# Two hybrid transformer blocks on one core: narrow products of TensorE cut into two column halves, 64-row products alternated between the row halves

## The chip, the cores and the metric

The kernel runs on one core of a Trainium2 chip. A core has TensorE (the matrix engine, PE below; its loads of stationary operands are shown apart, as PEld), VectorE (DVE), ScalarE (ACT), GpSimd (POOL) and SyncE (SP, which only issues transfers here). All of them run their own instruction streams and meet at semaphores. The metric is the device time of one execution in microseconds, the median of three runs.

## The reference, cut to what matters

One sequence of 256 rows of width 1024 passes through a first block (an RWKV-7 mixer with 8 heads of 64, beside a retention mixer with 8 heads, then a convolutional feed-forward part) and a second one (a Mamba-2 mixer with 32 heads of 64, a layer of window attention with 16 query heads of 64 on 4 key heads, and two gated embeddings). Everything is float32. The products that the change touches come from four places:

```python
def step(S, inp):                                   # RWKV-7, one row after the other
    r_t, k_t, v_t, w_t, kk_t, a_t = inp
    sa = jnp.einsum('bhvk,bhk->bhv', S, -kk_t)
    S = (S * w_t[:, :, None, :]
         + sa[..., None] * (kk_t * a_t)[:, :, None, :]
         + v_t[..., None] * k_t[:, :, None, :])
    y = jnp.einsum('bhvk,bhk->bhv', S, r_t)
    return S, y
...
s = jnp.einsum('bihd,bjhd->bhij', qc, kc) * decay_mask              # retention
...
y_diag = jnp.einsum('bcijg,bcijgr,bcjgrp->bcigrp', cb, decay, xdt)  # Mamba-2
...
e = jnp.exp(scores - m)                                             # window attention
probs = e / (jnp.sum(e, axis=-1, keepdims=True) + jnp.exp(sink - m))
out = jnp.einsum('bnhgqk,bnkhd->bnqhgd', probs.astype(v.dtype), vv)
```

## The kernel before

The kernel is written engine by engine: each engine has its own function, its order is the order in which the code stands, and semaphores are set by hand. The rows are held as two tiles of 128. Eight banks of PSUM, `PS[0]` to `PS[7]`, take the results of TensorE; `take(pe, key, bank)` makes PE wait until the former content of a bank has been emptied, `fill` marks the last product of a bank, and `empty` is what the reading engine (mostly DVE or ACT) reports.

Most of the work of PE is dense: 256 rows times weights that stream in as 123 units of up to 1 MB. Each weight and each row operand is split into an upper and a lower float32r part, ACT making the upper and DVE the lower one, and a product is three matmuls (`mm3`, lines 437 to 439 of the profile) that read 256 or 512 moving columns. SP issues the transfer of a unit as soon as the slot of the unit four before is free.

Between these stand the products of the mixers, in plain float32 with `mm`. One `mm` in plain float32 shows in the trace as two load-and-multiply pairs, called passes here, so 16 products appear as x32. The ones that the change touches:

- The recurrence of RWKV-7 is done in two chunks of 128 rows (`n` = 0 and 1). For each chunk PE first makes matrices of 128 by 128 per head from operands that hold two heads, one in rows 0 to 63 and one in rows 64 to 127: the products `m` (lines 653 and 654, 64 rows, 256 moving columns, heads in banks 0 to 3 in turn) and `L` (line 660, 64 rows, 128 moving columns, even heads in bank 4 after the fourth head, odd heads in bank 5 after the sixth). DVE masks the `m` of each head out of its bank in line 2147. After that come `dense` pieces on PE, an inversion by seven levels, and the blocks `rhs` (lines 700 and 703), `sa` (710) and `y` (718, 722, 723). In those last three a stationary matrix of 128 by 128 meets 64 moving columns for each of 8 heads; 700 and 718, for `n` = 1 alone, read 128 moving columns from the state `s0`.
- The scores of the retention (`scores_of`, line 740): 64 rows, 128 moving columns, first four products of even heads into bank 2, then four of odd heads into bank 3.
- Mamba-2 has four groups of 8 heads and two chunks. `diagonal(g, n)` (line 889) makes 8 products with 64 moving columns; the loop over `STEPS` places it between dense pieces (`z_piece`, `out_tile`) and the products `spread` (line 881). DVE joins the result in line 2466, and by way of several DVE and ACT steps the rows of the group are scaled in line 2485; PE transposes them then in `group_turns` (line 426).
- Window attention works through 12 units `z`. `values(z)` (line 1076) multiplies 128 by 128 pieces of the transposed exponentials with 65 moving columns (64 of the values and one of ones, which gives the sum). In the loop a dense piece comes first, then four transposes (426), then `scores(z + 2)` (lines 1057 and 1060; 1060 has 64 rows), and then `values(z)`; for the last two units there are no scores left.

Of the kernel before, what the change touches and what calls it, by code (L numbers as in the profile page):

```python
# [155 lines left out]
def build(nc, io, out, where, ncols):  # L156
    ctx = ExitStack()
    with ctx:
# [259 lines left out]
        def _(pe):  # L418
# [15 lines left out]

            def mm3(out, a, b, start, stop):

                mm(out, a[0], b[0], start=start, stop=False)  # L437
                mm(out, a[0], b[1], start=False, stop=False)  # L438
                return mm(out, a[1], b[0], start=False, stop=stop)  # L439
# [205 lines left out]
            for n in range(2):  # L645
# [3 lines left out]
                for hd in range(8):  # L649
                    p, o = hd // 2, hd % 2  # L650
                    r = slice(64 * o, 64 * o + 64)
                    ps = take(pe, ("m", n, hd), hd % 4)
                    mm(ps[:, 0:256], bt[r, p, n, :], zr[r, p, n, :], start=True, stop=True)
                    fill(mm(ps[:, 256:512], kt[r, p, n, :], zr[r, p, n, :], start=True, stop=True), ("m", n, hd))
                    if hd in (3, 5):
                        o = hd // 5
                        r = slice(64 * o, 64 * o + 64)
                        ps = take(pe, ("L", n, o), 4 + o)
                        for p in range(4):
                            last = mm(ps[:, P * p:P * p + P], zr[r, p, n, 0:P], bt[r, p, n, :], start=True, stop=True)  # L660
                        fill(last, ("L", n, o))
# [36 lines left out]
                for p in range(4):  # L698
                    if n:
                        mm(ps[:, P * p:P * p + P], zr[:, p, n, 0:P], s0[:, p, :], start=True, stop=False)  # L700
                    for o in range(2):
                        hd = 2 * p + o
                        last = mm(ps[:, 64 * hd:64 * hd + 64], mats[:, hd, 2, :], vrow[:, n, 64 * hd:64 * hd + 64],
                                  start=(n == 0), stop=(n == 0 or o == 1))
# [4 lines left out]
                for hd in range(8):  # L709
                    last = mm(ps[:, 64 * hd:64 * hd + 64], invT[:, hd, :], rhs[:, 64 * hd:64 * hd + 64],  # L710
                              start=True, stop=True)
# [4 lines left out]
                for p in range(4):  # L716
                    if n:
                        mm(ps[:, P * p:P * p + P], zr[:, p, n, P:2 * P], s0[:, p, :], start=True, stop=False)
                    for o in range(2):
                        hd = 2 * p + o  # L720
                        c = slice(64 * hd, 64 * hd + 64)
                        mm(ps[:, c], mats[:, hd, 3, :], vrow[:, n, c], start=(n == 0), stop=False)
                        last = mm(ps[:, c], mats[:, hd, 1, :], sa[:, c], start=False, stop=(n == 0 or o == 1))
# [11 lines left out]
            def scores_of(n):  # L735
                for o in range(2):
                    r = slice(64 * o, 64 * o + 64)
                    ps = take(pe, ("s", n, o), 2 + o)
                    for p in range(4):
                        last = mm(ps[:, P * p:P * p + P], kTr[r, p, P * n:P * n + P], qT[r, p, P * n:P * n + P],  # L740
                                  start=True, stop=True)
                    fill(last, ("s", n, o))
# [325 lines left out]
            def values(z):  # L1068
# [1699 lines left out]
```

How the kernel before makes its waits and increments, by code:

```python
        def part_free(eng, n):  # L356
            if n >= PARTS:
                eng.wait_ge(*unit_done[n - PARTS])
# [6 lines left out]
        def take(pe, key, bank):  # L366
            if uses[bank]:
                pe.wait_ge(psum_emptied[bank], uses[bank])
            uses[bank] += 1
            use_of[key] = (bank, uses[bank])
            return PS[bank]
# [4 lines left out]
        def full(eng, key):  # L376
            bank, n = use_of[key]
            eng.wait_ge(psum_full[bank], n)
            return PS[bank]
# [4 lines left out]
        def emptied(eng, *keys):  # L384
            for key in keys:
                bank, n = use_of[key]
                eng.wait_ge(psum_emptied[bank], n)
# [41 lines left out]
            def norm_turns(n, tiles=(0, 1)):  # L429
                for i in tiles:
                    for key, bank, k0, m in pieces(n, i):
                        pe.wait_ge(sem("rows_scaled"), 2 * (2 * n + i) + (2 if k0 + m > 4 else 1))
                        turns(key, bank, [hs[:, i, P * k:P * k + P] for k in range(k0, k0 + m)])
# [7 lines left out]
            def unit(name):  # L441
                n = index[name]
                pe.wait_ge(lowers, n + 2)
                return tiles(part(upper, PARTS, n), n), tiles(part(lower, LOADS, n), n)
# [30 lines left out]
            def first_turned(name, keys):  # L476
# [3 lines left out]
                w = tiles(part(upper, PARTS, n), n), tiles(part(lower, LOADS, n), n)  # L480
                for half in range(2):
                    pe.wait_ge(lowers, half + 1)
                    for c in range(2):
# [70 lines left out]
            def xT_ready(n, blocks):  # L554
                pe.wait_ge(sem("xT_lower_ready"), 16 * n + blocks)
```

## Time and profile before

| | |
|---|---|
| Three runs | 944.45, 944.76 and 944.95 us, median 944.76 us |
| The profiled execution, from its first to its last instruction | 943.0 us |
| PE busy with matmuls | 909.9 us, 96% of the span |
| PE loading stationary operands (overlaps the former) | 799.4 us, 85% |
| DVE, ACT, POOL busy | 685.4, 513.4 and 96.6 us |
| HBM | 144 GB/s over the span |

The profiled execution is known by its span alone; the median of the runs lies 1.8 us above it. Matmuls are pipelined, and the record of one is longer than the distance at which the next follows it, so the price of a matmul is read from starts: the start of the first of a series, the start of what comes next, and their number. A group written "128\*64 128x256" gives the rows and columns of the stationary operand and the shape of the moving one.

### The profile page before, as it was taken

The numbers are of one execution on the slowest core, as the hardware profiler recorded it, in microseconds if no ns is written. First come the engines' busy times: TensorE is split into PE (matmuls) and PEld (weight loads), VectorE is DVE, ScalarE is ACT, GpSimd is POOL, SyncE is SP. The second block draws the span as 40 slices with busy tenths as digits, with TensorE's granted clock in tenths as the row PEclk, the third lists the DMA queues.
The fourth block names the chain that finished last, engine by engine and source line by source line (L and its number), as shares of the span: only waits on it lengthen the run. The fifth ranks groups of instructions, "written<-read, shape, count | busy, mean of one in ns | idle before, by whom it ended". The sixth has DMA issues, their size and how long they took to land.

```text
span 943.0 us, 14451 instructions
## 1 busy us (share of the span) xinstructions
PE 909.9 (96%) x5705; PEld 799.4 (85%) x5705; DVE 685.4 (73%) x970; ACT 513.4 (54%) x734; POOL 96.6 (10%) x91
## 2 busy tenths in 40 slices
PE   6999999999999989999999899999999998999998
PEld 6998998988888769999988689988878786878777
DVE  6688836783878678888863667787687687776665
ACT  6863332233555366656643655766475667477543
POOL 6002421430000000000000000006320000000000
PEclk9999999999999999999999999999999999999999
DMA  9543132212465364665655544643223453632231
GB/s 307 169 148 107 59 107 62 84 46 90 159 220 178 135 220 138 201 201 179 200 201 180 178 135 140 201 160 131 90 91 129 151 178 131 205 123 90 90 110 69
DMA packets 80979, 136.63 MB, mean 145 GB/s; under 512 B 3957, under 2 KB 46545, under 8 KB 80912
## 3 DMA queue, kind: packets, MB, share of 16 engines
q1 hardware_dynamic: 78800, 131.17, 42.1%
q0 software_dynamic: 2112, 4.53, 1.5%
q8 instruction: 46, 0.75, 0.3%
q14 instruction: 21, 0.17, 0.1%
HBM read 134.64 MB, written 1.05 MB: 144 GB/s over the span
## 4 chain that ended last, share of the span: by engine, by line
PE 63%; DVE 6%; ACT 5%; issue 3%; DMA 1%; DVEq 0%; ACTq 0%
PE bank L437 18%; PE bank L439 17%; PE bank L438 17%; PE bank L426 3%; DVE lower L1861 2%; ACT upper L1297 2%; PE bank L1076 1%; PE bank L881 1%; PE bank L889 1%; PE bank L1060 1%; DVE arena L2401 1%; ACT arena L1777 1%; PE bank L684 1%; DMA loaded<-in_ffn_w_up 1%; DMA loaded<-in_ple_gate_w 1%
## 5 line engine op out<-in xcount | busy, mean ns | idle before, releaser
L1861 DVE TENSOR_TENSOR lower<-loaded,upper 128x2048 fp32r<-128x2048 f32 x122 | 279.7, 2296 | 123.6 <-ACT upper L1297 121.5
L1297 ACT ACTIVATE upper<-loaded 128x2048 fp32r<-128x2048 f32 x122 | 231.9, 1903 | 115.3 <-PE bank L439 101.5
L437 PE MATMUL bank<-xT_upper,upper 128*128 128x256 f32 (+1 forms) x664 | 187.4, 282 | 2.0 <-DVE xT_lower L1926 1.8
L438 PE MATMUL bank<-xT_lower,upper 128*128 128x256 f32 (+1 forms) x664 | 185.7, 280 | 0.0
L439 PE MATMUL bank<-xT_upper,lower 128*128 128x256 f32 (+1 forms) x664 | 185.6, 280 | 0.0
L437 PE MATMUL bank<-upper,xT_upper 128*128 128x512 f32 (+1 forms) x360 | 146.2, 406 | 4.7 <-DVE lower L1861 3.5
L439 PE MATMUL bank<-upper,xT_lower 128*128 128x512 f32 (+1 forms) x360 | 139.8, 388 | 0.0
L438 PE MATMUL bank<-lower,xT_upper 128*128 128x512 f32 (+1 forms) x360 | 139.3, 387 | 0.0
L437 PEld LDWEIGHTS bank<-xT_upper,upper 128*128 128x128 f32 (+1 forms) x664 | 125.8, 190 | 3.3 <-issue 2.7
L438 PEld LDWEIGHTS bank<-xT_lower,upper 128*128 128x128 f32 (+1 forms) x664 | 125.9, 190 | 0.1
L439 PEld LDWEIGHTS bank<-xT_upper,lower 128*128 128x128 f32 (+1 forms) x664 | 125.9, 190 | 0.1
L437 PE MATMUL bank<-upper,split_arena 128*128 128x512 f32 x296 | 121.0, 409 | 2.9 <-DVE split_arena L1926 2.1
L438 PE MATMUL bank<-lower,split_arena 128*128 128x512 f32 x296 | 117.3, 396 | 0.0
L439 PE MATMUL bank<-upper,split_arena 128*128 128x512 f32 x296 | 117.2, 396 | 0.0
L1396 ACT ACTIVATE arena<-bank 128x512 f32<-128x512 f32 (+1 forms) x91 | 51.5, 588 | 117.5 <-PE bank L672 55.3
L437 PEld LDWEIGHTS bank<-upper,xT_upper 128*128 128x128 f32 x360 | 68.1, 189 | 19.5 <-DVE lower L1861 4.8
L439 PEld LDWEIGHTS bank<-upper,xT_lower 128*128 128x128 f32 x360 | 67.7, 188 | 14.7
L438 PEld LDWEIGHTS bank<-lower,xT_upper 128*128 128x128 f32 x360 | 68.0, 189 | 12.2 <-issue 0.5
L437 PEld LDWEIGHTS bank<-upper,split_arena 128*128 128x128 f32 x296 | 56.0, 189 | 17.4 <-DVE lower L1861 2.1
L439 PEld LDWEIGHTS bank<-upper,split_arena 128*128 128x128 f32 x296 | 55.8, 189 | 13.7
L438 PEld LDWEIGHTS bank<-lower,split_arena 128*128 128x128 f32 x296 | 56.1, 189 | 12.4 <-issue 0.5
L426 PE MATMUL bank<-consts,arena 128*128 128x128 f32 (+2 forms) x333 | 49.4, 288 | 15.1 <-DMA arena<-in_norm_mix_pre 4.8
(340 smaller groups left out, 1209.4 us busy)
## 6 DMA issues: line engine op xcount, KB each, us to landing
loaded<-in_w_in SPq DMA_DIRECT2D x26, 1024.0 KB, 5.1
loaded<-in_ffn_w_up SPq DMA_DIRECT2D x22, 1024.0 KB, 5.1
loaded<-in_ssm_in_w SPq DMA_DIRECT2D x20, 1024.0 KB, 5.3
loaded<-in_ffn_w_down SPq DMA_DIRECT2D x11, 1024.0 KB, 5.0
loaded<-in_ssm_out_w SPq DMA_DIRECT2D x8, 1024.0 KB, 5.0
loaded<-in_ple_gate_w SPq DMA_DIRECT2D x8, 1024.0 KB, 5.1
loaded<-in_attn_in_w SPq DMA_DIRECT2D x8, 1024.0 KB, 5.2
loaded<-in_w_branch_ret SPq DMA_DIRECT2D x4, 1024.0 KB, 5.0
```

What stands on the lines that cost most here:

```text
L426: last = pe.transpose(ps[0:n, j * P:j * P + m], a, ident[0:m, 0:m])
L437: mm(out, a[0], b[0], start=start, stop=False)
L438: mm(out, a[0], b[1], start=False, stop=False)
L439: return mm(out, a[1], b[0], start=False, stop=stop)
L684: last = mm(ps[:, P * e:P * e + P], a[:, hd, :], b[:, hd, :], start=True, stop=True)
L881: last = mm(ps[:, P * e:P * e + P], later[:, z % 2, e, :], const("incl"), start=True, stop=True)
L889: last = mm(ps[:, 64 * e:64 * e + 64], wT[:, n, e, :], xd[:, n, 64 * hd:64 * hd + 64], start=True, stop=True)
L1060: last = mm(ps[:, w * e:w * e + w], aqT[r, u, nh * gh * n + e, P * n:P * n + P], akT[r, u, 0:w], start=False, stop=(e == nh - 1))
L1076: last = mm(ps[:, 65 * e:65 * e + 65], aeT[:, z % 2, P * (kt_ * e + s):P * (kt_ * e + s) + P], vv[:, s, 2 * u + o, :], start=(s == 0), sto ...
L1297: A(part(upper, PARTS, n), part(loaded, LOADS, n), ACT.Copy).then_inc(uppers, 1)
L1396: empty(A(dst, ps[0:part_, 0:w], func), key)
L1861: TT(part(lower, LOADS, n), part(loaded, LOADS, n), part(upper, PARTS, n).bitcast(F32), sub) \
```

## The change

A new helper `halves` replaces `mm` for the products of `rhs`, `sa`, `y`, `diagonal` and `values`. It cuts the 128 stationary columns into two sets of 64, each of which reads the same moving columns and writes its own half of the partitions of the bank. The products that have 64 rows (`m`, `L` and the scores of the retention) are issued alternately for rows 0 to 63 and rows 64 to 127, which belong to two banks; for `m` this means that both banks of a pair of heads are waited for before the first product of the pair, and both sets of `L` now stand after the fourth head. No value is computed otherwise than before.

```diff
+            def halves(ps, c, a, b, start, stop):
+
+                mm(ps[0:64, c], a[:, 0:64], b, start=start, stop=stop)
+                return mm(ps[64:P, c], a[:, 64:P], b, start=start, stop=stop)
...
-                for hd in range(8):
-                    p, o = hd // 2, hd % 2
-                    r = slice(64 * o, 64 * o + 64)
-                    ps = take(pe, ("m", n, hd), hd % 4)
-                    mm(ps[:, 0:256], bt[r, p, n, :], zr[r, p, n, :], start=True, stop=True)
-                    fill(mm(ps[:, 256:512], kt[r, p, n, :], zr[r, p, n, :], start=True, stop=True), ("m", n, hd))
-                    if hd in (3, 5):
...
+                rows_ = (slice(0, 64), slice(64, P))
+                for p in range(4):
+                    mps = [take(pe, ("m", n, 2 * p + o), (2 * p + o) % 4) for o in range(2)]
+                    for o in range(2):
+                        mm(mps[o][:, 0:256], bt[rows_[o], p, n, :], zr[rows_[o], p, n, :], start=True, stop=True)
+                    for o in range(2):
+                        fill(mm(mps[o][:, 256:512], kt[rows_[o], p, n, :], zr[rows_[o], p, n, :], start=True, stop=True),
+                             ("m", n, 2 * p + o))
+                    if p == 1:
+                        lps = [take(pe, ("L", n, o), 4 + o) for o in range(2)]
...
-                        mm(ps[:, P * p:P * p + P], zr[:, p, n, 0:P], s0[:, p, :], start=True, stop=False)
+                        halves(ps, slice(P * p, P * p + P), zr[:, p, n, 0:P], s0[:, p, :], True, False)
...
-                    last = mm(ps[:, 64 * hd:64 * hd + 64], invT[:, hd, :], rhs[:, 64 * hd:64 * hd + 64],
-                              start=True, stop=True)
+                    c = slice(64 * hd, 64 * hd + 64)
+                    last = halves(ps, c, invT[:, hd, :], rhs[:, c], True, True)
...
-                        mm(ps[:, c], mats[:, hd, 3, :], vrow[:, n, c], start=(n == 0), stop=False)
-                        last = mm(ps[:, c], mats[:, hd, 1, :], sa[:, c], start=False, stop=(n == 0 or o == 1))
+                        halves(ps, c, mats[:, hd, 3, :], vrow[:, n, c], n == 0, False)
+                        last = halves(ps, c, mats[:, hd, 1, :], sa[:, c], False, n == 0 or o == 1)
...
-                for o in range(2):
-                    r = slice(64 * o, 64 * o + 64)
-                    ps = take(pe, ("s", n, o), 2 + o)
-                    for p in range(4):
-                        last = mm(ps[:, P * p:P * p + P], kTr[r, p, P * n:P * n + P], qT[r, p, P * n:P * n + P],
+                ps = [take(pe, ("s", n, o), 2 + o) for o in range(2)]
+                for p in range(4):
+                    for o in range(2):
+                        r = slice(64 * o, 64 * o + 64)
+                        last = mm(ps[o][:, P * p:P * p + P], kTr[r, p, P * n:P * n + P], qT[r, p, P * n:P * n + P],
...
-                    last = mm(ps[:, 64 * e:64 * e + 64], wT[:, n, e, :], xd[:, n, 64 * hd:64 * hd + 64],
-                              start=True, stop=True)
+                    last = halves(ps, slice(64 * e, 64 * e + 64), wT[:, n, e, :], xd[:, n, 64 * hd:64 * hd + 64], True, True)
...
-                        last = mm(ps[:, 65 * e:65 * e + 65], aeT[:, z % 2, P * (kt_ * e + s):P * (kt_ * e + s) + P],
-                                  vv[:, s, 2 * u + o, :], start=(s == 0), stop=(s == kt_ - 1))
+                        last = halves(ps, slice(65 * e, 65 * e + 65), aeT[:, z % 2, P * (kt_ * e + s):P * (kt_ * e + s) + P],
+                                      vv[:, s, 2 * u + o, :], s == 0, s == kt_ - 1)
```

Three places show how PE's order moves. The lines of the changed kernel are five higher up to the first replaced block; 437 and 438 are the two lines of `halves` there. The first place is the block `m` and `L` of one chunk, from the third head on; even banks belong to rows 0 to 63 and odd banks to rows 64 to 127. Before:

```order
L653 MATMUL bank2<-arena 128x256
L654 MATMUL bank2<-arena 128x256
L653 MATMUL bank3<-arena 128x256
L654 MATMUL bank3<-arena 128x256
L660 MATMUL bank4<-arena 128x128 x4
L653 MATMUL bank0<-arena 128x256
L654 MATMUL bank0<-arena 128x256
L653 MATMUL bank1<-arena 128x256
L654 MATMUL bank1<-arena 128x256
L660 MATMUL bank5<-arena 128x128 x4
```

And in the changed kernel:

```order
L658 MATMUL bank2<-arena 128x256
L658 MATMUL bank3<-arena 128x256
L660 MATMUL bank2<-arena 128x256
L660 MATMUL bank3<-arena 128x256
L666 MATMUL bank4<-arena 128x128
L666 MATMUL bank5<-arena 128x128
L666 MATMUL bank4<-arena 128x128
L666 MATMUL bank5<-arena 128x128
...
L658 MATMUL bank0<-arena 128x256
L658 MATMUL bank1<-arena 128x256
L660 MATMUL bank0<-arena 128x256
```

Every neighbour is now of the other row half, and the second set of `L` has moved ahead of the fifth and sixth head.

The second place is the block `sa` on PE; all blocks of `halves` look like it. Before it is eight products of 64 moving columns on all 128 columns of the array:

```order
L710 MATMUL bank5<-arena 128x64 x8
```

In the changed kernel it begins so, and goes on to 16 rows:

```order
L437 MATMUL bank5<-arena 64x64
L438 MATMUL bank5<-arena 64x64
L437 MATMUL bank5<-arena 64x64
L438 MATMUL bank5<-arena 64x64
L437 MATMUL bank5<-arena 64x64
```

Each product has become two neighbours, the first for partitions 0 to 63 of the bank, the second for 64 to 127.

The third place is the scores of the retention on PE, before:

```order
L740 MATMUL bank2<-arena 128x128 x4
L740 MATMUL bank3<-arena 128x128 x4
```

And in the changed kernel:

```order
L748 MATMUL bank2<-arena 128x128
L748 MATMUL bank3<-arena 128x128
L748 MATMUL bank2<-arena 128x128
L748 MATMUL bank3<-arena 128x128
L748 MATMUL bank2<-arena 128x128
```

Here too the row halves alternate from the first product on.

## Rows read from the trace of the kernel before

**Rows 1.** The page, part 1: span; busy us (share of it) xinstructions.

```profile
span 943.0 us, 14451 instructions
...
PE 909.9 (96%) x5705; PEld 799.4 (85%) x5705; DVE 685.4 (73%) x970; ACT 513.4 (54%) x734; POOL 96.6 (10%) x91
```

**Rows 2.** The page, part 4: the chain that ended last, by engine.

```profile
PE 63%; DVE 6%; ACT 5%; issue 3%; DMA 1%; DVEq 0%; ACTq 0%
```

**Rows 3.** Groups by shape, PE: xcount | busy us, mean ns of one | idle before.

```profile
L889 PE MATMUL bank<-arena 128*128 128x64 f32 x128 | 15.2, 272 | 0.0
L1076 PE MATMUL bank<-arena 128*128 128x65 f32 x96 | 13.3, 281 | 1.6 <-ACT arena L1396 1.4
...
L723 PE MATMUL bank<-arena 128*128 128x64 f32 x32 | 6.2, 275 | 0.0
...
L700 PE MATMUL bank<-arena 128*128 128x128 f32 x8 | 1.7, 295 | 0.0
```

**Rows 4.** PE in order of time, block `y`: start us, us, line, shape, xpasses.

```profile
142.24 0.39 PE L723 MATMUL bank<-arena 128*128 128x64 f32 x2
...
145.37 0.39 PE L723 MATMUL bank<-arena 128*128 128x64 f32 x2
...
145.87 0.39 PE L731 MATMUL bank<-arena 128*128 128x128 f32 x2
...
147.21 0.39 PE L731 MATMUL bank<-arena 128*128 128x128 f32 x2
```

**Rows 5.** Groups by shape, PEld: loads of 128 and of 32 columns.

```profile
L437 PEld LDWEIGHTS bank<-xT_upper,upper 128*128 128x128 f32 x656 | 125.0, 190 | 3.3 <-issue 2.7 <-DVE lower L1853 0.4
...
L437 PEld LDWEIGHTS bank<-xT_upper,upper 128*32 128x32 f32 x8 | 0.9, 108 | 0.1
```

**Rows 6.** The chain in order of time, 228 to 246 us: start us, us, what.

```profile
230.65 1.73 PE bank L765 x8
```

**Rows 7.** PE in order of time, block `m` of the second chunk.

```profile
149.46 0.60 PE L654 MATMUL bank<-arena 64*128 64x256 f32 x4
149.89 0.70 PE L653 MATMUL bank<-arena 64*128 64x256 f32 x4
...
150.75 1.05 PE L660 MATMUL bank<-arena 64*128 64x128 f32 x8
```

**Rows 8.** PE in order of time, end of the products on 32 columns.

```profile
591.91 0.28 PE L438 MATMUL bank<-xT_lower,upper 128*32 128x256 f32 x1
592.02 0.28 PE L439 MATMUL bank<-xT_upper,lower 128*32 128x256 f32 x1
592.14 0.28 PE L437 MATMUL bank<-xT_upper,upper 128*128 128x256 f32 x1
```

**Rows 9.** PE in order of time around the first scores of the retention.

```profile
234.51 0.39 PE L438 MATMUL bank<-lower,xT_upper 128*128 128x512 f32 x1
234.74 0.40 PE L439 MATMUL bank<-upper,xT_lower 128*128 128x512 f32 x1
235.07 1.71 PE L740 MATMUL bank<-arena 64*128 64x128 f32 x16
236.71 0.50 PE L437 MATMUL bank<-upper,xT_upper 128*128 128x512 f32 x1
237.04 0.40 PE L438 MATMUL bank<-lower,xT_upper 128*128 128x512 f32 x1
```

**Rows 10.** DVE in order of time, block `m` of the first chunk.

```profile
79.70 1.29 DVE L2147 TENSOR_TENSOR arena<-bank,consts 128x512 f32<-128x512 f32 x2 [0.24 <-PE bank L654]
```

**Rows 11.** Waits of PE: us in total, times, longest us.

```profile
PE bank L426 <- DVE arena L2485: 1.6, 2, 1.4
...
PE bank L672 <- DVE arena L2161: 0.3, 2, 0.2
```

**Rows 12.** DVE in order of time before PE's longest wait in Mamba-2.

```profile
686.35 1.29 DVE L2460 SCALAR_TENSOR_TENSOR arena<-arena,bank 128x512 f32<-128x512 f32 x2 [0.22 <-DVE split_arena L2493]
...
698.23 0.88 DVE L2485 TENSOR_SCALAR arena<-arena,small 128x512 f32<-128x512 f32 x2
```

More of the change, by code:

```diff
@@ L648, in _ @@
                     turns(("kbT", 1), 3, [bt[:, p, 0, :] for p in range(4)])
-                for hd in range(8):
-                    p, o = hd // 2, hd % 2
-                    r = slice(64 * o, 64 * o + 64)
-                    ps = take(pe, ("m", n, hd), hd % 4)
-                    mm(ps[:, 0:256], bt[r, p, n, :], zr[r, p, n, :], start=True, stop=True)
-                    fill(mm(ps[:, 256:512], kt[r, p, n, :], zr[r, p, n, :], start=True, stop=True), ("m", n, hd))
-                    if hd in (3, 5):
-                        o = hd // 5
-                        r = slice(64 * o, 64 * o + 64)
-                        ps = take(pe, ("L", n, o), 4 + o)
-                        for p in range(4):
-                            last = mm(ps[:, P * p:P * p + P], zr[r, p, n, 0:P], bt[r, p, n, :], start=True, stop=True)
-                        fill(last, ("L", n, o))
+                rows_ = (slice(0, 64), slice(64, P))
[8 more added lines that the diff above has]
+                        lps = [take(pe, ("L", n, o), 4 + o) for o in range(2)]
+                        for p4 in range(4):
+                            for o in range(2):
+                                last = mm(lps[o][:, P * p4:P * p4 + P], zr[rows_[o], p4, n, 0:P], bt[rows_[o], p4, n, :],
+                                          start=True, stop=True)
+                                if p4 == 3:
+                                    fill(last, ("L", n, o))
                 dense(("L", n))
@@ L699, in _ @@
                     if n:
-                        mm(ps[:, P * p:P * p + P], zr[:, p, n, 0:P], s0[:, p, :], start=True, stop=False)
+                        halves(ps, slice(P * p, P * p + P), zr[:, p, n, 0:P], s0[:, p, :], True, False)
                     for o in range(2):
                         hd = 2 * p + o
-                        last = mm(ps[:, 64 * hd:64 * hd + 64], mats[:, hd, 2, :], vrow[:, n, 64 * hd:64 * hd + 64],
-                                  start=(n == 0), stop=(n == 0 or o == 1))
+                        c = slice(64 * hd, 64 * hd + 64)
+                        last = halves(ps, c, mats[:, hd, 2, :], vrow[:, n, c], n == 0, n == 0 or o == 1)
                 fill(last, ("rhs", n))
@@ L709, in _ @@
                 for hd in range(8):
-                    last = mm(ps[:, 64 * hd:64 * hd + 64], invT[:, hd, :], rhs[:, 64 * hd:64 * hd + 64],
-                              start=True, stop=True)
+                    c = slice(64 * hd, 64 * hd + 64)
+                    last = halves(ps, c, invT[:, hd, :], rhs[:, c], True, True)
                 fill(last, ("sa", n))
@@ L717, in _ @@
                     if n:
-                        mm(ps[:, P * p:P * p + P], zr[:, p, n, P:2 * P], s0[:, p, :], start=True, stop=False)
+                        halves(ps, slice(P * p, P * p + P), zr[:, p, n, P:2 * P], s0[:, p, :], True, False)
                     for o in range(2):
@@ L735, in scores_of @@
             def scores_of(n):
-                for o in range(2):
-                    r = slice(64 * o, 64 * o + 64)
-                    ps = take(pe, ("s", n, o), 2 + o)
-                    for p in range(4):
-                        last = mm(ps[:, P * p:P * p + P], kTr[r, p, P * n:P * n + P], qT[r, p, P * n:P * n + P],
+                ps = [take(pe, ("s", n, o), 2 + o) for o in range(2)]
+                for p in range(4):
+                    for o in range(2):
+                        r = slice(64 * o, 64 * o + 64)
+                        last = mm(ps[o][:, P * p:P * p + P], kTr[r, p, P * n:P * n + P], qT[r, p, P * n:P * n + P],
                                   start=True, stop=True)
-                    fill(last, ("s", n, o))
+                        if p == 3:
+                            fill(last, ("s", n, o))
             def outputs_of(n):
```

## The prediction

> **What bounds the kernel.** I read the page first: PE is busy for 909.9 of 943.0 us, DVE for 685.4 [rows 1]. Then the chain that ended last: 63% of it is PE, DVE and ACT have 6% and 5% [rows 2]. So time taken from PE counts almost in full, unless another engine is waited for right behind the place. Third, the groups by shape tell how much of PE the change touches [rows 3]: `diagonal` (889) has 128 passes and `values` (1076) 96; 723 has 32, as have 703, 710 and 722; 700 has 8, as has 718. That is 352 passes of 64 or 65 moving columns and 16 of 128, or 176 and 8 products of two passes. None of these groups waits, but for 1.4 us of `values` behind ACT.
>
> **What a pass costs, and why.** The record of a pass is no price (275 ns); starts are. In `y`, 28 passes lie between the starts at 142.24 and 145.37 [rows 4], so one takes 0.112 us. In the block right behind it the moving operand is twice as wide, and 12 passes lie between 145.87 and 147.21: again 0.112 us. So the moving columns don't set the pace. The load does: a load of 128 columns shows 190 ns and one of 32 shows 108 ns [rows 5], which is 82 ns for 96 columns or 0.85 ns a column, and 128 x 0.85 = 109 ns. The stream itself costs, in a series that it bounds, 1.73 us for 8 passes of 256 columns [rows 6]: 0.216 us a pass, 0.84 ns a column, so 54 ns for 64 columns and 108 ns for 128. Hence a pass of a half, with 64 columns to load, should take 0.112 - 64 x 0.00085 = 0.057 us, still bound by its load.
>
> A product costs 2 x 0.112 = 0.223 us now. Cut in halves it is four passes. If the halves follow each other, it costs 4 x 0.057 = 0.228 us; if a pass of one half runs beside one of the other, 2 x 0.057 = 0.114 us. The 8 products with 128 moving columns are bound by the stream then: 4 x 0.112 = 0.448 us one after the other, 0.224 side by side.
>
> **Which of the two?** The trace before has no column halves. The nearest rows are the row halves: in `m`, four passes of 256 columns, two heads in different row halves, take 149.89 - 149.46 = 0.43 us [rows 7], so 0.108 us each, half of the 0.216 us that such a pass takes on the whole array. Loads and streams of the two halves do run side by side, and PE finds them a few passes apart by itself. I take the same for the column halves, because they too use separate parts of the array and of the bank. But both column halves read the same rows of the operands, which row halves don't; that is what I don't know, so "one after the other" stays as the other end.
>
> The Trainium skill speaks on both sides here. Its page "TensorE: Matmul & The Clock Gate", Part 3, "The mechanism", says that a load overlaps with a running matmul only when their row groups differ, which column halves don't; by that, the halves would follow each other. The trace agrees for row halves; for one whole array it doesn't, since a load of 109 ns and a stream of 54 ns could not fit in 112 ns without overlap. The table "Measured speedup vs the span model" of the same part gives 2.38 times for three column tiles, which no run here shows.
>
> **Entering and leaving the halves.** Where the row split of the array changes, PE loses time. Full passes of 512 columns start 0.23 us apart; from the last one to the first scores it is 0.33 us, and the load, else hidden, comes after that [rows 9]: 0.10 + 0.11 = 0.2 us. On the way out the first full pass again takes 0.33 instead of 0.23 us, its load being exposed too: 0.2 us. The only change of column split in the trace is that from 32 columns to 128: the next pass starts 0.12 us after the last, as within the series (0.11) [rows 8], so it costs nothing. I take nothing, from the row that is nearest in kind, and keep 0.2 us as the other end. There are 26 blocks of halves (2 each of `rhs`, `sa`, `y`, 8 `diagonal`, 12 `values`), so 52 ways in or out; ten `values` stand behind scores with 64 rows, where a change of split is there already. 42 x 0.2 = 8.4 us is that end.
>
> The Trainium skill's page "TensorEngine Tiling (Array Packing)", "Key Properties", says that changing the tiling mode drains TensorE. By that rule the 8.4 us would come on top. The trace agrees for row splits and shows no such gap behind the 32 columns.
>
> **The row halves.** *Scores.* 16 passes take 236.71 - 235.07 = 1.64 us [rows 9]; even and odd heads stand as two blocks of 8 passes, so little overlaps. In turns they need 8 x 0.112 = 0.90 us and the 0.2 us of the way in and out that are in the 1.64: saving 0.54, twice 1.1 us. *m and L.* The first four heads already run in pairs [rows 7], and the eight passes of the first `L` stand alone for 1.05 us. What comes after must wait for banks that DVE empties. Waiting for both banks of a pair makes the fifth head start one DVE step (0.6 us) later, but the sixth with it; the second `L` is out of the way by then. DVE waits 0.24 us for PE before its seventh head [rows 10], in both chunks; this is what goes. PE may end its block 0.5 us earlier, but the inversion behind it waits for DVE anyway [rows 11], so I count 0.5 us in all (bounds 0 and 1.1).
>
> **What is lost again.** The dense pieces behind the blocks have their weights long since, and the values of attention wait for ACT's copy of transposed exponentials, which starts before `scores` and is not moved. In Mamba-2 it is different: PE waits 1.4 us for DVE's scaled rows (2485), and a second time for 0.2 [rows 11]. DVE works from 686.35 to 698.23 nearly without a gap before the first of them [rows 12], so the two `diagonal` blocks that PE does meanwhile gain nothing: 2 x 8 x 0.109 = 1.7 us. The same for one block before the second wait: 0.9. Together 2.6 us (bounds 0 and all eight blocks, 7.0).
>
> **The sum.** Side by side: 176 x (0.223 - 0.114) = 19.2 us, the other 8 products nothing; scores 1.1, `m` 0.5; less 2.6: 18.2 us. The profiled execution spans 943.0, so 924.8; the median of the runs lies 1.8 above the span, so **926.6 us**. Its own range: with nothing lost in Mamba-2, 1.1 for `m` and a half pass bound by the stream (0.054, worth 1.1 us), 922; with all of `diagonal` lost, 931.
>
> **Rivals.** First, side by side with a drained array at each change: 926.6 + 8.4 = 935. A half overlap (0.17 us a product: 9.3 + 1.6 - 1.5 = 9.4 us) gives 935 too. For it: the 0.2 us of row splits; against it: rows 8.
>
> Second, the change does not do what it says: halves follow each other, without drain. Then 176 x 0.005 + 8 x 0.225 = 2.7 us are added and 1.6 of the row halves saved: 944.8 + 1.1 = 945.9, no measurable change. The same happens if PE can't start passes closer than the 0.056 us that this needs; no row shows a closer series. For it: the same rows are read twice over; against it: rows 7.
>
> Third, slower: halves follow each other, and each way in or out drains, so that 2.7 + 8.4 - 1.6 = 9.5 us are added: 954. With the halves one after the other 1.1 us are added already, so this rival decides, with 1.9 us, as soon as a way in or out costs more than 0.8 / 42 = 0.02 us.
>
> **How the numbers follow.** Faster or slower by 0.2% (1.9 us) is about what a measurement of this kernel can tell from no change. Side by side without drain 0.52, with drain or in part 0.17, one after the other without drain 0.16, with drain 0.15. The first two are faster, the third lies within 0.2% (with an edge of 0.01 to faster), the fourth is slower. The first two hold only 0.69, so the range takes in the third: 922 to 946.5, with 0.85.
>
> **What the profile after would show.** Right: in `diagonal`, 32 half passes in about 0.9 us instead of 16 in 1.7, starts of both halves close together; no gap between a dense pass and the first half; scores in about 1.1 us; PE's wait for line 2485 grown from 1.6 to about 4 us. Wrong: half passes 0.057 us apart one by one (the second or third case), or dense passes that start 0.3 us after the last half instead of 0.1 (first or third); a wait of `values` for ACT that grows would mean that attention was not PE's.

## The result, and the profile after

The changed kernel takes 936.5 us (median of four runs, 934.0 to 938.1) against 944.6 us before: a ratio of 0.991, with a 95% interval of 0.9893 to 0.9930. That is 8.1 us less, where 18.2 were forecast. A second comparison of the same two kernels, further down, gave 0.9894 (0.9875 to 0.9914), 10 us.

The page, parts 1 and 4, which answer to [rows 1, 2]:

```profile
span 936.3 us, 15199 instructions
...
PE 895.7 (96%) x6073; PEld 780.3 (83%) x6073; DVE 685.4 (73%) x970; ACT 513.3 (55%) x734; POOL 98.3 (11%) x91
...
PE 63%; DVE 6%; ACT 6%; issue 3%; DMA 1%; DVEq 0%; ACTq 0%
```

PE is still what the kernel waits for, and it is 14 us less busy. The first block `rhs`, PE in order of time (start us, us, line, shape, xpasses), first before, then after:

```profile
134.13 0.39 PE L439 MATMUL bank<-upper,xT_lower 128*128 128x512 f32 x1
134.36 1.89 PE L703 MATMUL bank<-arena 128*128 128x64 f32 x16
136.06 0.48 PE L437 MATMUL bank<-upper,xT_upper 128*128 128x512 f32 x1
136.37 0.40 PE L438 MATMUL bank<-lower,xT_upper 128*128 128x512 f32 x1
```

```profile
134.48 0.40 PE L444 MATMUL bank<-upper,xT_lower 128*128 128x512 f32 x1
134.80 0.27 PE L437 MATMUL bank<-arena 128*64 128x64 f32 x1
134.81 0.27 PE L438 MATMUL bank<-arena 128*64 128x64 f32 x1
134.91 0.22 PE L437 MATMUL bank<-arena 128*64 128x64 f32 x1
134.92 0.22 PE L438 MATMUL bank<-arena 128*64 128x64 f32 x1
134.97 0.22 PE L437 MATMUL bank<-arena 128*64 128x64 f32 x1
...
135.73 0.22 PE L437 MATMUL bank<-arena 128*64 128x64 f32 x1
135.73 0.22 PE L438 MATMUL bank<-arena 128*64 128x64 f32 x1
135.88 0.50 PE L442 MATMUL bank<-upper,xT_upper 128*128 128x512 f32 x1
136.22 0.40 PE L443 MATMUL bank<-lower,xT_upper 128*128 128x512 f32 x1
```

Two things are to be seen. The halves do run side by side: left and right start within 0.01 us of each other, and 13 pairs lie between 134.97 and 135.73, so a pair takes 0.058 us, as forecast (0.057). And the ends of the block are not free: the first half starts 0.32 us after the last full pass (0.23 before), the second pair 0.11 us after the first, and the second full pass behind the block comes 0.49 us after the last half (before, 0.40 after the last whole pass, whose start is 134.36 + 1.89 - 0.275). From the last full pass ahead to the second one behind it were 2.24 us before and are 1.74 now: 0.50 saved, where 8 products by 0.109 would have been 0.87.

The scores of the retention, which answer to [rows 9]:

```profile
230.16 0.40 PE L444 MATMUL bank<-upper,xT_lower 128*128 128x512 f32 x1
230.49 1.16 PE L748 MATMUL bank<-arena 64*128 64x128 f32 x16
231.58 0.50 PE L442 MATMUL bank<-upper,xT_upper 128*128 128x512 f32 x1
231.92 0.39 PE L443 MATMUL bank<-lower,xT_upper 128*128 128x512 f32 x1
```

From full pass to second full pass 1.76 us, before 2.30: the 0.54 of the forecast. The waits of PE, which answer to [rows 11] (us in total, times, longest us):

```profile
PE bank L426 <- DVE arena L2493: 4.1, 2, 3.4
PE bank L658 <- DVE arena L2155: 2.2, 2, 1.3
...
PE bank L437 <- ACT arena L1404: 1.8, 3, 0.7
...
PE bank L680 <- DVE arena L2169: 0.9, 2, 0.5
...
PE bank L904 <- DVE arena L2474: 0.8, 2, 0.6
```

The wait for the scaled rows (now line 2493) has grown from 1.6 to 4.1 us, as forecast, and that for DVE's joined results (904, before 896) from 0.2 to 0.8. The wait of `values` for ACT (here 437) has grown from 1.4 to 1.8 us, which was not forecast. PE now waits inside `m` (658), where DVE has no gap any more, which answers to [rows 10]; part of what `m` and `L` gain is given back at 680, the inversion.

```profile
76.29 5.05 DVE L2155 TENSOR_TENSOR arena<-bank,consts 128x512 f32<-128x512 f32 x8
```

**Where the time went.** The code of PE's dense passes is the same in both kernels, so the distances between their starts can be compared around each block. They are shorter by 0.53 us for each of the four blocks `rhs` and `sa` (mean), by 1.38 for each `y` (mean of two), by 0.52 for each `diagonal` and by 0.29 for each `values`: 2.1 + 2.8 + 4.2 + 3.5 = 12.5 us in place of 19.2. Scores give 1.1, `m` and `L` 0.3. In Mamba-2, waits and what they bring take 4.2 back (the run with whole diagonal blocks shows it): from the dense pass ahead of the first `diagonal` to those behind the last wait, PE needs as long as before, within 0.05 us. One of the twelve `values` gives its 0.3 us back, as PE waits 0.41 instead of 0.10 us for ACT there. That makes 9.4 us. In a second profile of the same kernel the same sum gives 8.1, as Mamba-2 takes 5.5 back there; 8.1 and 10 us were measured. The spans of the two profiles, 6.7 and 10.8 us below that of before, also hold what the last section tells.

### The profile page after: what moved, and what is told of

Read it like the earlier page. It is cut to its first block, busy times and chain, and to the rows that moved or that the text cites. A ratio compares the mean times of both kernels' runs of the same rounds, so it can differ in the third digit from the quotient of the medians.

```text
span 936.3 us, 15199 instructions
## 1 busy us (share of the span) xinstructions
PE 895.7 (96%) x6073; PEld 780.3 (83%) x6073; DVE 685.4 (73%) x970; ACT 513.3 (55%) x734; POOL 98.3 (11%) x91
## 4 chain that ended last, share of the span: by engine, by line
PE 63%; DVE 6%; ACT 6%; issue 3%; DMA 1%; DVEq 0%; ACTq 0%
PE bank L442 18%; PE bank L444 18%; PE bank L443 18%; PE bank L426 3%; DVE lower L1869 2%; ACT upper L1305 2%; PE bank L437 2%; PE bank L890 1%; PE bank L1068 1%; DVE arena L2409 1%; ACT arena L1785 1%; PE bank L692 1%; DMA loaded<-in_ple_gate_w 1%; DMA loaded<-in_ffn_w_up 1%; ACT arena L1404 1%
## 5 line engine op out<-in xcount | busy, mean ns | idle before, releaser
L443 PEld LDWEIGHTS bank<-lower,xT_upper 128*128 128x128 f32 x360 | 67.8, 188 | 12.5 <-issue 0.5
L443 PEld LDWEIGHTS bank<-lower,split_arena 128*128 128x128 f32 x296 | 56.3, 190 | 12.5 <-issue 0.5
```

## The experiments

**The row part alone and the column part alone.** In the first, `halves` is one whole product again; in the second, `m`, `L` and the scores stand as before.

```diff
-                mm(ps[0:64, c], a[:, 0:64], b, start=start, stop=stop)
-                return mm(ps[64:P, c], a[:, 64:P], b, start=start, stop=stop)
+                return mm(ps[:, c], a, b, start=start, stop=stop)
```

> The kernel with the row halves alone: m, L and the scores alternate between the row halves, all other products are whole. The theory (the two halves of the columns run side by side, and every change between a whole and a halved stationary tile costs about 0.18 us) takes the row part from the trace of the change: scores 2 x 0.53 us, m and L some 0.2 us each after what the inversion gives back, so 1.5 us less than before: 943.1 us. The rival (what is missing of the forecast was lost in the row part) has it at 944.6 us or above. By the prediction's sum it was 1.6 us less: 943.0 us.

> The kernel with the column halves alone: m, L and the scores stand as before. The theory (a price of about 0.36 us for each of 26 blocks that is entered and left, 19.2 us less 9.4 us, less what the later wait for VectorE takes back, 2.6 us) gives 7.2 us less than before: 937.4 us; by what the time of the change itself leaves, 8.1 less 1.5, it is 938.0 us. The rival (the loss sits in the row part) gives 929 us.

The rows alone: 944.1 us (12 runs, 941.6 to 950.4), ratio 0.9999 (0.9977 to 1.0021), which can't tell 1.5 us from nothing. In its trace the distances around `m` with `L` are 0.47 shorter, twice, with 0.29 given back each time, and those around the scores 0.55, twice: 1.4 us. The halves alone: 938.7 us, ratio 0.9929 (0.9905 to 0.9953), as the theory has it; the rival's 929 is out. So the loss does not sit in the row part.

**One half after the other.** In `diagonal`, all left halves, then all right ones:

```diff
-                for e in range(8):
-                    last = halves(ps, slice(64 * e, 64 * e + 64), wT[:, n, e, :], ...)
+                for c0 in (0, 64):
+                    for e in range(8):
+                        last = mm(ps[c0:c0 + 64, 64 * e:64 * e + 64], wT[:, n, e, c0:c0 + 64], ...)
```

> In the eight diagonal blocks all left halves come first and then all right halves, so that neighbours in time use the same columns of TensorE; the number of passes is the same. The theory (two passes run at once because they stand on different columns) has each block at 32 slots of 0.058 us in place of 16: 8 x 0.93 = 7.4 us over the changed kernel, 944.0 us, with one change into the split and one out of it per block as before. The rival that passes of 64 columns are cheap wherever they stand gives 936.5 us; the rival that a load must also wait for the end of the pass on its own columns gives 32 slots of about 0.11 us, 8 x 2.6 = 21 us more, 957 us.

Measured: 937.4 us, ratio 0.9909 (0.9878 to 0.9940), which by the time alone is the rival's "cheap wherever they stand". The trace says otherwise. A block in it, and the same block of the changed kernel:

```profile
650.22 1.90 PE L899 MATMUL bank<-arena 128*64 128x64 f32 x32
652.04 0.50 PE L442 MATMUL bank<-upper,xT_upper 128*128 128x512 f32 x1
```

```profile
654.49 0.27 PE L437 MATMUL bank<-arena 128*64 128x64 f32 x1
...
655.58 0.50 PE L442 MATMUL bank<-upper,xT_upper 128*128 128x512 f32 x1
655.91 0.39 PE L443 MATMUL bank<-lower,xT_upper 128*128 128x512 f32 x1
```

From the first half to the first full pass it is 1.82 us in place of 1.09. So neighbours on different columns are what makes the halves run at once: 0.73 us for each block, 0.93 expected. (The last start of a half is 650.22 + 1.90 - 0.22 = 651.90, 1.68 us or 29 slots of 0.058 after the first: about three right halves had already run beside the last left ones.) Of the 6 us that the eight blocks add, PE's waits give most back: the one for scaled rows falls from 4.1 to 1.2 us, the one at 904 from 0.8 to 0.2, and the granted clock, which falls behind the wait in the changed kernel (shown below), stays at 1.00. That the time hardly moved is the first sign that the diagonal blocks stand before a wait.

**More changes of the split.** In `diagonal` every second product is whole:

```diff
+                    product = halves if e % 2 == 0 else whole
-                    last = halves(ps, slice(64 * e, 64 * e + 64), ...)
+                    last = product(ps, slice(64 * e, 64 * e + 64), ...)
```

> In the eight diagonal blocks every second product is whole again, so that each block changes between whole and halved tiles eight times in place of two. Theory (0.18 us for each change): 4 products of a block lose the gain of a halved one (4 x 0.10 = 0.4 us) and six more changes cost 1.1 us: 8 x 1.5 = 12 us over the changed kernel, 948.5 us. Rival (changes cost nothing and the missing gain lies elsewhere, in the pace of the wide passes or in waits for VectorE): 8 x 0.4 = 3.2 us over, 939.8 us.

Measured: 939.1 us, ratio 0.9932 (0.9909 to 0.9955). Again the time is near the rival's figure and the trace decides. One period of two products:

```profile
651.50 0.27 PE L437 MATMUL bank<-arena 128*64 128x64 f32 x1
651.51 0.27 PE L438 MATMUL bank<-arena 128*64 128x64 f32 x1
...
651.77 0.43 PE L442 MATMUL bank<-arena 128*128 128x64 f32 x2
652.13 0.27 PE L437 MATMUL bank<-arena 128*64 128x64 f32 x1
```

A period is 0.63 us. Its halves take 2 x 0.058 and its whole passes 2 x 0.112, 0.34 together; so one way in and out costs 0.29 us, and it costs that every time. A block is 1.31 us longer than with halves alone, eight blocks 10.5; the wait for scaled rows, down from 4.1 to 0.5 us, and what follows it hide some 4 of them, by the distances of the full passes. The price of a change is shown; 0.18 us was expected and 0.145 came out.

**Quarters of 32 columns**, in `diagonal` alone and in all cut products:

```diff
-                mm(ps[0:64, c], a[:, 0:64], b, start=start, stop=stop)
-                return mm(ps[64:P, c], a[:, 64:P], b, start=start, stop=stop)
+                for k in range(0, P, 32):
+                    last = mm(ps[k:k + 32, c], a[:, k:k + 32], b, start=start, stop=stop)
+                return last
```

> In the eight diagonal blocks each product is cut into four quarters of 32 stationary columns; the other blocks keep their halves. The trace of before shows that a change between 32 and 128 columns is free, that of the change itself that one between 64 and 128 is not (0.29 us for a way in and out in the run with alternating products). Theory A (it is the width: the tile of 32 columns needs no drain): the first quarter starts about 0.11 us after the last spread pass in place of 0.205, the first full pass is not held up either, and a slot shrinks from 0.058 to the 0.054 us of the stream: about 0.35 us less for each block, of which the waits for VectorE in this stage swallow most, so 935 to 936.5 us. Theory B (it is the position: tiles that do not begin at column 0 drain, whatever their width): ways in and out as with halves, 16 x 0.004 = 0.06 us less for each block, 936 us. The two are told apart by the starts in the trace, not by the time. If four passes do not run side by side but two, a block takes twice as long, 0.9 us more.

> All products that are cut in halves are cut into quarters of 32 columns. Theory A (32 columns need no drain): the 26 ways in and out, about 0.26 us each, go, and 176 x 2 slots shrink by 0.004 us: 6.8 + 1.4 = 8.2 us less, of which some 2 are lost to waits for VectorE: 930 us. Theory B (drain as with halves): 1.4 us less at most, 935 us. Theory C (passes of quarters can't be issued four in a slot of 0.054 us): slots of about twice the length, 352 x 0.054 = 19 us more, 955 us.

Measured: 936.3 us (0.9878 to 0.9934) and 935.2 us (0.9871 to 0.9928). Four quarters run side by side, 16 groups of four in a block:

```profile
653.64 1.10 PE L438 MATMUL bank<-arena 128*32 128x64 f32 x64
654.67 0.50 PE L443 MATMUL bank<-upper,xT_upper 128*128 128x512 f32 x1
655.01 0.39 PE L444 MATMUL bank<-lower,xT_upper 128*128 128x512 f32 x1
```

The way out is the same (0.34 us between the full passes), and the block is 0.05 us shorter (1.03 in place of 1.09 to the first full pass). So 32 columns alone do not make a change free. Of the two theories of this run that leaves B, and the next run tests what B says of the position.

**Which change drains, then?** To drain means here that the next load does not start beside the last pass ahead, as it does elsewhere, but is held up. The forecast's row of 32 columns [rows 8] was without a gap. This run makes narrow tiles that all begin at column 0: 32 or 64 columns alone in `diagonal` (plain float32), and 64 or 32 columns in some dense passes (float32r). The rest of those products is left out.

```diff
+                wide = (32, 64)[n]
-                    last = halves(ps, slice(64 * e, 64 * e + 64), wT[:, n, e, :], ...)
+                    last = mm(ps[0:wide, 64 * e:64 * e + 64], wT[:, n, e, 0:wide], ...)
...
+                        m = {1: 64, 3: 32}.get(t % 4, P) if f and t < 12 else P
-                        last = mm3(out_banks[i, f][:, :], both(ygT[g % 2], every, t % 4, slice(i * P, i * P + P)),
+                        last = mm3(out_banks[i, f][0:m, :], both(ygT[g % 2], every, t % 4, slice(i * P, i * P + m)),
...
```

> Asks which change of the stationary tile drains TensorE; to be read from the starts in the trace, not from the time. Work is left out: in the diagonal blocks of the first chunk only the left 32 columns of a product are made, in those of the second only the left 64, and in the first 12 tiles of the last product of Mamba-2 every second tile makes only the left 64 or left 32 columns of its second half. All these tiles begin at column 0. Quarters drained, so width alone is not it. Theory P (a tile that does not begin at column 0 makes the drain): no drain anywhere here, the load of the first narrow pass starts with the pass before it and the next whole pass follows after the usual 0.11 or 0.23 us. Theory T (the type: products of plain fp32, two passes each, drain when the width changes, products of one pass don't, such as the 32 columns in the rows of before): a load that starts 0.2 us after the last spread pass in the diagonal blocks, none at the one-pass tiles. Theory W (changes between 128 and 64 columns drain, 128 and 32 at column 0 don't): late loads at 64 columns alone, in both types. Theory L (what drains is a narrow tile whose load is of fewer columns than its stream would hide): all of them or none.

The loads (PEld) around a block of 32 columns in plain float32, and around one-pass tiles of 64 columns; then passes of PE, of line 890 ahead of the former and those that go with the latter:

```profile
647.78 0.41 PEld L890 LDWEIGHTS bank<-consts 128*128 128x128 f32 x3
648.31 0.92 PEld L899 LDWEIGHTS bank<-arena 128*32 128x32 f32 x16
...
679.95 0.14 PEld L442 LDWEIGHTS bank<-upper,split_arena 128*64 128x64 f32 x1
...
680.64 0.19 PEld L442 LDWEIGHTS bank<-upper,split_arena 128*128 128x128 f32 x1
```

```profile
647.66 0.72 PE L890 MATMUL bank<-consts 128*128 128x128 f32 x5
...
679.94 0.40 PE L444 MATMUL bank<-upper,split_arena 128*128 128x512 f32 x1
680.18 0.39 PE L442 MATMUL bank<-upper,split_arena 128*64 128x512 f32 x1
...
680.64 0.39 PE L444 MATMUL bank<-upper,split_arena 128*64 128x512 f32 x1
680.87 0.39 PE L442 MATMUL bank<-upper,split_arena 128*128 128x512 f32 x1
```

With one-pass tiles the load of 64 columns begins as the full pass ahead begins (679.95 and 679.94), so it is hidden, and the passes go on 0.23 us apart; the same on the way back. With plain float32 the last of the five passes of line 890 starts at 648.11 (their end, 648.38, less the 0.275 us of a record) and the first narrow load at 648.31, 0.20 us later, though this tile has 32 columns, begins at column 0 and has no neighbour. It is the same at every edge of this run: behind the spread passes the narrow plain load comes 0.20 us after the start of the last one, in seven blocks of either width, and at the one-pass tiles of either width the load starts within 0.01 us of the pass ahead. So theory P, which is theory B's position, is out, and so are W and L; the type is left: theory T. The two kinds of tile here also differ in their moving columns (64 and 512), which no run varies alone. The time of this run (930.2 us, one execution) says nothing, as work is left out.

The Trainium skill's page "PSUM — Partial Sum Buffer", section "The four PSUM rules", mentions that float32r matmuls force the instruction's column group to all four groups of 32. That fits these rows: a narrow float32r tile would then be no other split of the array at all. No run here shows the column group itself.

**Are the diagonal blocks worth anything?** They are whole again here:

```diff
-                    last = halves(ps, slice(64 * e, 64 * e + 64), wT[:, n, e, :], ...)
+                    last = mm(ps[:, 64 * e:64 * e + 64], wT[:, n, e, :], ..., start=True, stop=True)
```

> The eight diagonal blocks are whole again, everything else as in the change. Theory (what the diagonal blocks gain, 8 x 0.51 = 4.1 us, is given back at the waits for VectorE's scaled rows behind them): the waits shrink by about as much and the time stays within 1 us of the changed kernel, 936 to 937.5 us. Rival (the blocks count in full, the waits are of another origin): 936.5 + 4.1 = 940.6 us.

> The changed kernel once more, unaltered. In the profiles so far the passes of 256 columns between 350 and 470 us go at one of two paces, 0.1133 us (before, rows alone, series, alternating) or 0.1178 us (the change, halves alone), although the granted clock is 1.00 there in all of them and the code of this stretch is the same. Theory (the pace is drawn anew in each execution and has nothing to do with the kernel): times of this kernel spread over 4 to 5 us, and its profile may show either pace; if it shows the faster one in 350 to 470 us the span is about 932 us in place of 936.3. Rival (the pace belongs to the program): the profile shows 0.1178 us again, and all times lie within 1 us of 936.5.

Whole: 935.0 us, ratio 0.9903 (0.9884 to 0.9922). The changed kernel, unaltered, in the same comparison: 934.4 us, 0.9894 (0.9875 to 0.9914). So the gain of 4.2 us in eight blocks is worth about nothing: by the distances of the full passes, the stage with halves takes as long as with whole blocks in the first profile of the changed kernel (0.05 us less) and 1.3 us longer in the second. PE's waits between 640 and 740 us in the run with whole blocks are those of before again:

```profile
PE bank L426 <- DVE arena L2494: 1.6, 2, 1.4
PE bank L905 <- DVE arena L2475: 0.2, 1, 0.2
```

1.8 us against 4.9 with halves: 3.1 of the 4.2 that are lost. The rest is the clock. In the changed kernel PE's transposes come after a wait of 3.4 us, and PE's first 2.8 us of work behind it run at half the granted clock (1.2 GHz); in its second profile, with the same wait, it is the first 5.9 us. Here is one window of each; window us, PE, PEld, DVE, ACT, POOL, granted clock:

```profile
695.00:696.00 1.00, 1.00 (x4) 0.81 (x4) 0.03 (x1) 0.77 (x3) 0.00 (x0) 0.50 0.00 0
```

```profile
691.00:696.00 5.00, 5.00 (x14) 4.03 (x13) 2.23 (x6) 1.14 (x4) 0.00 (x0) 0.50 0.00 0
```

With whole blocks the longest wait is 1.4 us, and the granted clock is 1.00 over the whole stage:

```profile
640.00:745.00 105.00, 103.09 (x587) 87.40 (x587) 75.01 (x106) 62.93 (x101) 28.08 (x23) 1.00 0.33 113
```

More of the unaltered kernel's second profile is told below, with what was not expected.

**The values whole.** As before, in `values` alone; all else as in the change.

> The twelve blocks of the attention's values are whole again, everything else as in the change. Theory (a block gains 0.29 us, as its scores with 64 rows have drained TensorE ahead of it already, and nothing behind takes it back): 12 x 0.29 = 3.4 us over the changed kernel, whose three medians so far are 936.5, 936.5 and 934.4 us: 938 to 940 us. Rival (as in the diagonal blocks, a wait behind them swallows it): 935 to 936.5 us. By the prediction's term without a drain it would be 12 x 0.44 = 5.2 us.

937.9 us, ratio 0.9918 (0.9892 to 0.9943), just under the theory's span. One block, first whole, then (changed kernel) in halves:

```profile
842.19 1.11 PE L1084 MATMUL bank<-arena 128*128 128x65 f32 x8
...
843.43 0.40 PE L443 MATMUL bank<-lower,xT_upper 128*128 128x512 f32 x1
```

```profile
844.25 0.27 PE L437 MATMUL bank<-arena 128*64 128x65 f32 x1
...
845.21 0.40 PE L443 MATMUL bank<-lower,xT_upper 128*128 128x512 f32 x1
```

1.24 us to the second full pass against 0.96. In the distances this is 0.27 to 0.32 for eleven of the twelve blocks and nothing for the one with the longer wait for ACT, 3.0 us over the stage, not 12 x 0.44: here one change is paid, as the scores ahead have another split anyway (the last two blocks, which have no scores ahead, stand behind a wait of 0.7 us each).

**A version that the traces point to.** The five diagonal blocks ahead of the long wait whole, the last three and all other cut products in quarters:

```diff
+                    if 2 * g + n < 5:
+                        last = mm(ps[:, c], wT[:, n, e, :], ..., start=True, stop=True)
+                    else:
+                        last = halves(ps, c, wT[:, n, e, :], ..., True, True)
```

> A version that the traces point to: the first five diagonal blocks whole, as what they gain only lengthens PE's waits for VectorE (and the longest of these, 3.4 us, is followed by a granted clock of 0.5 for some 2 us, which the wait of 1.4 us in the run with whole diagonal blocks is not); the last three and all other cut products in quarters of 32 columns. From the traces against the changed kernel: five blocks whole give 0.9 us (2.7 us more in the blocks, 3.6 less at the waits and the clock behind them), quarters 0.05 us for each of 18 blocks and 3 diagonal ones, 1.1 us: 2.0 us less than the 936.5 and 934.4 us measured of it so far, so 932.5 to 934.5 us, with waits of 1.6 us for the scaled rows before the fifth group of transposes and 0.7 behind the last. Rival (the waits come from elsewhere, or the clock falls all the same): 935 to 937 us, with waits of 4 us.

932.8 us (932.1 to 933.8), ratio 0.9858 (0.9842 to 0.9875): the fastest here, and faster than the change in its first comparison (0.9893 to 0.9930); against the second the intervals just touch. Its waits for the scaled rows are 2.1 us in two, the longest 1.3, and the granted clock stays at 1.00 in that stage, as expected.

## Why the prediction was wrong

The direction was right, and so was the mechanism of the gain: the halves run side by side at 0.058 us a pair. That the time lies in the stated range is no merit of the sum, whose own range (922 to 931) missed it: the range had been widened for a rival that did not happen. Point by point:

- **The step that failed is "Entering and leaving the halves".** I saw both ends, 0.2 us from the row splits and nothing from the 32 columns, and took nothing, "from the row that is nearest in kind". It was the wrong row: those products are one-pass float32r, and the run with tiles at column 0 shows that such tiles change width without a stop, while plain float32 ones hold it up both ways. Measured: 19.2 - 12.5 = 6.7 us. That is about 0.35 for each of 14 blocks (0.29 for the way in and out, as in the alternating run; the rest, by my reading, because a whole block's first load was hidden behind the pass ahead) and 0.15 for each of 12 `values`. My other end was 8.4, and the first rival (935 us, chance 0.17) is what happened. Its 0.2 us for each way were not read rightly either: the first full pass takes 0.31 us behind a whole block as well (136.06 to 136.37 before), so the 0.10 that I read from the 0.33 behind the scores was hardly a price of the split.
  The Trainium skill's page "TensorEngine Tiling (Array Packing)", "Key Properties", whose rule I weighed and left out of the sum, says that a change of tiling mode drains TensorE. The trace agrees for plain float32, with 0.29 us for a way in and out, and shows no such gap at the narrow float32r tiles. The other rule there, that tiles load and multiply in parallel, agrees with the pairs of 0.058 us. The Trainium skill's page "TensorE: Matmul & The Clock Gate", Part 3, "The mechanism", which lets a load overlap a running matmul only when their row groups differ, does not agree with them.
- **"What is lost again"** had the right place and wait, and was too small: 4.2 in place of 2.6 us in the first profile, 5.5 in the second. I took the gain of three blocks as lost; it is that of all eight (my bound). The first block's 0.5 us go into the wait at 904, 2.5 us into the two for the scaled rows, and the rest goes to the clock, which fell behind the longer wait. That I had not thought of.
- **The slots and the scores** came out as worked out, 0.058 for 0.057 us and 0.54 each; **the row halves** of `m` and `L` gave 0.3 instead of 0.5 us. DVE's gap of 0.24 us [rows 10] is gone, and the inversion gives back 0.3 each time.
- **Attention** gave 0.3 us back to a wait for ACT, which I had put at nothing; I had named the growth of this wait as a sign of being wrong.
- The 8 products with 128 moving columns cost and gain nothing visible, as taken.

In sum 18.2 - 6.7 - 1.6 - 0.2 - 0.3 = 9.4 us by the first profile and 8.1 by the second, against 8.1 and 10 measured.

## What to carry to other kernels

Cutting narrow products into column halves doubles their rate only inside a block of them; in plain float32 a way in and out together cost about 0.3 us here, so count the blocks, not only the products, and price the change from a row of the same type of matmul. Before halving what stands ahead of a wait, look whether the wait ends later by the same amount: eight blocks here gained 4.2 us and gave 4.2 or more back. A time that does not move in an experiment is no proof that its step was free, as two runs here show; the starts in the trace are.

## What was not expected of the hardware

**Two paces of the same passes.** Between 350 and 470 us PE makes passes of 256 moving columns without a stop. In the first profile of the changed kernel, and in the second one of the same code, the windows from 360 to 460 us show:

```profile
360.00:460.00 100.00, 100.00 (x852) 100.00 (x851) 82.99 (x122) 63.11 (x91) 0.00 (x0) 1.00 0.58 190
```

```profile
360.00:460.00 100.00, 100.00 (x885) 100.00 (x884) 85.84 (x125) 64.59 (x95) 0.00 (x0) 1.00 0.61 198
```

The same 100 us, the same granted clock of 1.00, and 852 passes against 885: 0.1178 and 0.1133 us from start to start. Over the stretch this is 4.5 us, and the second profile's span was 932.2 us against 936.3, though other stretches differ too. The halves alone and the quarters in all products went at the slower pace too, the other profiles of this stretch at the faster one. So it is no effect of the change, and a good part of the scatter of the runs (934 to 938 us for the changed kernel, 941.6 to 950.4 for the rows alone) may come from it. To see what sets it, one pass in every second unit of the stretch was cut to its upper 64 rows:

```diff
+                        if name[:2] == "up" and name[-1] == "g" and c == 0 and k == 4:
+                            mm(ps[:, 0:T], w[0][0:64, k, c * P:c * P + P], xT[0][0:64, k, :], start=False, stop=False)
```

> Asks what sets the pace of the 128x256 passes between 350 and 470 us, 0.1133 us in seven profiles and 0.1178 us in three, over the whole stretch in each. In every second unit of that stretch (11 of 22) one pass multiplies only the upper 64 rows of its operands (the other 64 are left out), so that TensorE is drained some 11 times in the stretch. Theory D (the pace is fixed when TensorE comes out of a stop and holds until the next one): inside the stretch both paces stand side by side, with their borders at the short passes. Rival S (the pace is fixed once, as the granted clock rises to 1.00 near 350 us, and is kept whatever interrupts): one pace over the whole stretch. Each short pass costs some 0.2 to 0.3 us, 2 to 3 us in all.

This did not settle it: all pieces between the short passes went at 0.1133 us, which both theories allow, and the kernel took 938.3 us (937.4 to 939.2), with half the work of those passes left out. The 11 short passes made the stretch 4.5 us longer than in the second profile of the changed kernel, 0.4 us each in place of the 0.2 to 0.3 expected. What sets the pace stays open.

**A wait can cost more than its length.** At the wait for the scaled rows, the granted clock was 0.50 for what came behind it in all eight profiles in which PE had been without work for 3.4 or 3.5 us, and stayed at 1.00 in all five in which that was 1.2 to 1.4 us. But the length of the wait does not decide alone. In the run with alternating products PE was without work for 0.5 us there (693.48 to 693.97), and the clock was at 0.50 all the same:

```profile
695.00:696.00 1.00, 1.00 (x4) 0.81 (x3) 0.07 (x1) 0.89 (x4) 0.00 (x0) 0.50 0.00 0
```

How long it stayed there differed too, as the two profiles of the changed kernel show above. What sets these falls is open, and they are part of the scatter of the times.
